# Hybrid attention, gated-MLP and mixture-of-experts block: small transfers, the order of the gate's halves and the last modulation half

**Profiler page.** The page is one execution under the profiler, slowest core; times in us unless marked ns, Lnnn a source line. Parts: engine busy times, 40 slices in busy tenths (PEclk is TensorE's granted clock), DMA queues, the critical chain, the costliest instruction groups (busy, mean ns, idle before and its releaser), DMA issues.

```text
span 1462.6 us, 12044 instructions
## 1 busy us (share of the span) xinstructions
PE 1237.4 (85%) x4881; PEld 511.3 (35%) x4881; DVE 408.1 (28%) x735; ACT 170.5 (12%) x286; POOL 19.4 (1%) x62
## 2 busy tenths in 40 slices
PE   1798999985999799788999879799978899877974
PEld 1344355433444543222533223343222253222321
DVE  4333856787984600020001002001002000100104
ACT  2101122211101310000200000020000020000001
POOL 1000000000000000000000000000000000000001
PEclk9899899996999899999999999999999999999998
DMA  9789988862998499999999999999999999999992
GB/s 393 288 329 393 426 372 347 354 258 111 420 428 331 175 389 414 427 429 427 428 427 428 427 429 427 428 416 428 428 429 427 427 427 429 429 427 427 427 429 86
DMA packets 42598, 561.03 MB, mean 384 GB/s; under 512 B 5576, under 2 KB 6816, under 8 KB 8240
## 3 DMA queue, kind: packets, MB, share of 16 engines
q1 hardware_dynamic: 37456, 523.29, 85.0%
q0 software_dynamic: 2576, 35.65, 5.8%
q10 hardware_dynamic: 2512, 1.31, 0.3%
HBM read 558.10 MB, written 2.10 MB: 383 GB/s over the span
## 4 chain that ended last, share of the span: by engine, by line
PE 46%; DMA 43%; DVE 8%; ACT 1%; issue 1%; ACTq 0%; DVEq 0%
DMA ring<-in_w_up 36%; PE ps L1409 14%; PE ps L1227 10%; PE ps L1434 6%; PE ps L1181 6%; PE ps L1370 5%; DMA Z<-in_w_spatial 3%; DVE ring L721 2%; DMA ring<-in_w_down 2%; DMA ring<-in_w_ada 1%; PE ps L1383 1%; PE ps L1157 1%; DMA ring<-in_w_gmlp 1%; DVE ring L717 1%; PE ps L1207 1%
## 5 line engine op out<-in xcount | busy, mean ns | idle before, releaser
L1409 PE MATMUL ps<-ring,X 128*64 128x512 f32 x2048 | 462.7, 600 | 98.2 <-DMA ring<-in_w_up 47.0
L1409 PEld LDWEIGHTS ps<-ring,X 128*64 128x64 f32 x2048 | 140.6, 137 | 416.4 <-issue 249.7
L1434 PE MATMUL ps<-ring,bias_rows 128*64 128x512 f32 x1024 | 228.9, 599 | 13.1 <-DMA ring<-in_w_down 9.3
L1060 DVE TENSOR_TENSOR mod_rows<-mod_rows,ps 128x512 f32<-128x512 f32 x16 | 11.0, 688 | 811.1 <-ACT mod_rows L566 811.1
L1227 PE MATMUL ps<-ring,T 128*128 128x512 f32 x512 | 224.2, 599 | 5.9 <-DMA ring<-in_w_gmlp 3.6
L1227 PEld LDWEIGHTS ps<-ring,T 128*128 128x128 f32 x512 | 97.9, 192 | 128.9 <-issue 121.2
L1434 PEld LDWEIGHTS ps<-ring,bias_rows 128*64 128x64 f32 x1024 | 70.8, 137 | 158.5 <-issue 134.4
L721 DVE SCALAR_TENSOR_TENSOR ring<-ring,vec_cols 128x1024 f32<-128x1024 f32 x88 | 113.1, 1285 | 3.1
L1181 PE MATMUL ps<-ring,T 128*128 128x512 f32 x192 | 91.0, 637 | 5.3 <-ACT T L423 5.3
L1370 PE MATMUL ps<-gain_rows,Z 128*128 128x256 f32 x256 | 68.1, 419 | 1.6 <-DVE gain_rows L1028 1.6
L566 ACT ACTIVATE mod_rows<-ps 128x512 f32<-128x512 f32 x16 | 9.6, 597 | 505.3 <-PE ps L1409 505.3
(11 more groups left out here) (224 smaller groups left out, 489.5 us busy)
## 6 DMA issues: line engine op xcount, KB each, us to landing
ring<-in_w_gate SPq DMA_DIRECT2D x64, 2048.0 KB, 23.0
ring<-in_w_up SPq DMA_DIRECT2D x64, 2048.0 KB, 24.1
ring<-in_w_down SPq DMA_DIRECT2D x64, 2048.0 KB, 25.6
ring<-in_w_ada SPq DMA_DIRECT2D x48, 2048.0 KB, 16.2
ring<-in_w_gmlp POOLq DMA_DIRECT2D x8, 2048.0 KB, 13.1
ring<-in_w_out POOLq DMA_DIRECT2D x8, 2048.0 KB, 11.7
ring<-in_w_qkv SPq DMA_DIRECT2D x8, 1536.0 KB, 8.6
X<-in_x SPq DMA_DIRECT2D x2, 1024.0 KB, 6.2
```

Source lines behind the costliest of these rows:

```text
L1409: ins = M.matmul(ps[64 * h:64 * h + 64, q % 2, :], xT[:, k, BLK * m:BLK * m + BLK], ada_slot(s)[:, j, CH * h:CH * h + CH], start=(k == 0), ...
L1434: ins = M.matmul(ps[64 * r:64 * r + 64, 5 + cc, :], w, down_slot(s)[:, j, 1024 * h + CH * cc:1024 * h + CH * cc + CH], start=(k == 0), sto ...
```

**Starting point.**

| | before |
|---|---|
| median of 3 runs (lowest to highest) | 1467.05 us (1462.52 to 1467.14) |
| profiled execution, its own time | 1464.31 us |
| span of the profiled execution | 1462.6 us |
| busy: TensorE, VectorE, ScalarE, GpSimd | 1237.4, 408.1, 170.5, 19.4 us |
| read from memory | 558.10 MB, 383 GB/s over the span |

**Task.**

```python
mod = silu(c) @ w_ada + b_ada                       # 2048 -> 6 x 2048
sh1, sc1, gt1, sh2, sc2, gt2 = split(mod, 6)
a = rms_norm(x, g_mix_pre) * (1 + sc1) + sh1
z = a @ w_in                                        # 2048 -> 3584: q 1024, k 256, v 256, u 1024, gate's v 1024
y_attn = window_attention(rope(q), rope(k), v, sink)
vf = gelu(z_v); vf = (vf - mean) * rsqrt(var + EPS) * gmlp_norm_g      # per head of 128
mixed = einsum('hpq,bcqhd->bcphd', w_spatial, vf) + b_spatial
y_gmlp = gelu(z_u) * mixed
mix = concat([rms_norm(y_attn, g_group[:1024]), rms_norm(y_gmlp, g_group[1024:])]) @ w_out
h = x + gt1 * rms_norm(mix, g_mix_post)
f = rms_norm(h, g_ffn_pre) * (1 + sc2) + sh2
# router: best of 4 groups, best 2 of its 4 experts; 16 experts of 2048 -> 1024 -> 2048
y = sum over experts of (silu(f @ w_gate) * (f @ w_up) * weight) @ w_down
out = h + gt2 * rms_norm(y, g_ffn_post)
```

**Patch.**

- The small vectors come as one transfer of ready columns (the arrangement is made where the weights are laid out); the positions, the sink, the transposed `w_spatial`, the gains and the router's parts are loaded from GpSimd's queue. Their transposes on TensorE go away.
- In quarters 1 to 3 VectorE makes `sc1` as well as `sh1`.
- The projections of the gate take v's two chunks first and u's last (`CHUNK_AT`), in other banks (`CHUNK_BANK`). The norm of v, the mixing and the gating are placed earlier in VectorE's, ScalarE's and TensorE's order; `b_spatial` is added on ScalarE. The transposes of y stand between half projections and go to another buffer (`yT`).
- The order of the modulation's halves is changed (GT2 last). Its last half is made by 32 matmuls on TensorE after the output projection, with a sum over four row groups, instead of on VectorE.

```diff
-SC1, SH1, GT1, GT2, SH2, SC2 = range(6)
+SC1, SH1, GT1, SH2, SC2, GT2 = range(6)
...
+CHUNK_AT = {3: O_G, 4: O_G + CH, 5: O_U, 6: O_U + CH}
+CHUNK_BANK = {3: 4, 4: 0, 5: 0, 6: 4, 7: 0, 8: 4, 9: 0, 10: 4}
...
+            pool.dma_start(pos_i[:], positions).then_inc(angle_in, 16)
+            pool.dma_start(sink_b[:], sink[0:1, :].broadcast_to([P, HEADS])).then_inc(late_in, 16)
+            for t in range(TT):
+                pool.wait_ge(normed[t], 1)
+            pool.dma_start(wsT.rearrange("p h q -> p (h q)"), w_spatial_T).then_inc(late_in, 16)
+            pool.dma_start(gain_v, gmlp_g.rearrange("a h d -> a (h d)").broadcast_to([P, HEADS * HD])).then_inc(late_in, 16)
+            pool.dma_start(router_b[:, 0:GROUPS], b_rg[0:1, :].broadcast_to([P, GROUPS])).then_inc(late_in, 16)
+            pool.dma_start(router_b[:, GROUPS:], b_re.rearrange("a g e -> a (g e)").broadcast_to([P, E])).then_inc(late_in, 16)
+            pool.dma_start(w_router[:], w_rt.rearrange("(p k) e -> p k e", k=KC)).then_inc(late_in, 16)
...
-            act.dma_start(vec_rows[0:16, :], c.rearrange("a (k p) -> (a k) p", p=P)).then_inc(c_in, 16)
-            act.dma_start(vec_rows[16:32, :], g_group.rearrange("a (k p) -> (a k) p", p=P)).then_inc(vec_in, 16)
-            act.dma_start(vec_rows[32:40, :], b_spatial[0]).then_inc(vec_in, 16)
-            act.dma_start(vec_rows[40:56, :], b_ada[0, D:2 * D].rearrange("(k p) -> k p", p=P)).then_inc(vec_in, 16)
-            act.dma_start(vec_rows[56:72, :], b_ada[0, 0:D].rearrange("(k p) -> k p", p=P)).then_inc(vec_in, 16)
-            act.dma_start(vec_rows[72:88, :], g_mix_pre.rearrange("a (k p) -> (a k) p", p=P)).then_inc(vec_in, 16)
-            act.wait_ge(c_in, 16)
-            nc.scalar.activation(vec_rows[0:16, :], vec_rows[0:16, :], ACT.Silu).then_inc(c_silu, 1)
-            act.dma_start(w_sp, w_spatial[0].rearrange("h p q -> p h q")).then_inc(sp_in, 16)
+            act.dma_start(vec_cols[:], columns).then_inc(cols_in, 16)
+            act.wait_ge(cols_in, 16)
+            nc.scalar.activation(vec_cols[:, 0:16], vec_cols[:, 0:16], ACT.Silu).then_inc(c_silu, 1)
...
@@ -698,8 +718,10 @@
                     V.tensor_copy(to, src).then_inc(t_out[0], 1)
 
             for q in range(1, QUARTERS):
-                sh1_products(q, 2)
-                sh1_products(q, 3)
+                for half in range(2):
+                    quarter_products(q, sh1_sum, 2, half)
+                for half in range(2):
+                    quarter_products(q, sc1_sum, 0, half)
                 cols1(q)
...
-            scores(1)
-            products(6, range(3, 4))
-            products(7, range(3))
-            probs_out(1)
-
-            dve.wait_ge(y_square, 2)
-            ch.link(rsqrt_mean(stats[:, 52:54], stats[:, 48:50], 1024))
-            for t in range(TT):
-                ins = V.tensor_scalar(zv[:, t, 0:1024], zv[:, t, 0:1024], stats[:, 52 + t:53 + t], None, ALU.mult)
-            ins.then_inc(y_ready, 1)
-
-
-            products(7, range(3, 4))
...
-                ins.then_inc(gated, 1)
+                    V.tensor_tensor(v, v, gain_v[:, CH * (m - 3):CH * (m - 3) + CH], ALU.mult).then_inc(vn_ready, 1)
+
+            def gate(m):
+
+                for t in range(TT):
+                    dve.wait_ge(mixed_out, 2 * (m - 5) + t + 1)
+                    dve.wait_ge(z_out, 2 * m + t + 1)
+                    u = zv[:, t, CHUNK_AT[m]:CHUNK_AT[m] + CH]
...
+            norm_v(3)
+            products(5, range(3, 4))
+            products(6, range(1))
+            probs_out(0)
+            for n in range(2):
+                t_copy("q1", n, qT[:, 4 * n:4 * n + 4, :])
+            scores(1)
+            norm_v(4)
+            products(6, range(1, 4))
+            probs_out(1)
+
+            dve.wait_ge(y_square, 2)
+            ch.link(rsqrt_mean(stats[:, 52:54], stats[:, 48:50], 1024))
+            for t in range(TT):
+                ins = V.tensor_scalar(zv[:, t, 0:1024], zv[:, t, 0:1024], stats[:, 52 + t:53 + t], None, ALU.mult)
+            ins.then_inc(y_ready, 1)
+            gate(5)
             for n in range(4):
                 yT_copy(n)
-            dve.wait_ge(y_square, 4)
+            products(7, range(2))
+            gate(6)
+            dve.wait_ge(y_square, 6)
...
             parts_copy(1)
+            dve.wait_ge(slot_free[3], HALVES)
+            dve.wait_ge(bias_in, 16 * (HALVES - FIRST))
+            dve.wait_ge(gainrow_in, 16 * n_gained[LAST])
+            ch.link(V.tensor_tensor(last_rows, last_acc, bias_rows[:], ALU.add))
+            V.tensor_tensor(last_rows, last_rows, gain_rows[:], ALU.mult).then_inc(rows_ready, 1)
...
-            project(3)
+            def project(m, half):
+
+                lhs, bank = (T, CHUNK_BANK[m]) if m < WIN else (yT, CHUNK_BANK[m])
+                pe.wait_ge(chunk_in[half], 16 * (m + 1 - EARLY_CHUNKS))
+                for t in range(TT):
...
             attend(0)
             q_tile(1)
             scores(1)
-            pe.wait_ge(o_out, 1)
-            project(5)
-            widen(6)
+            both(5)
             attend(1)
-            pe.wait_ge(o_out, 2)
-            project(6)
-            widen(7)
-            pe.wait_ge(z_out, 2 * WIN)
             for n in range(4):
                 hh, t = n // 2, n % 2
                 pe.wait_ge(vn_ready, n + 1)
                 if n >= 2:
-                    pe.wait_ge(gated, n - 1)
+                    pe.wait_ge(mixed_out, n - 1)
+                else:
+                    pe.wait_ge(z_out, 11 + n)
                 for k in range(4):
                     h = 4 * hh + k
-                    ins = M.matmul(ps[:, W0B + n % 2, HD * k:HD * k + HD], wsT[:, h, :],
+                    ins = M.matmul(ps[:, n % 2, HD * k:HD * k + HD], wsT[:, h, :],
                                    zv[:, t, O_G + HD * h:O_G + HD * h + HD], start=True, stop=True)
                 ins.then_inc(mixed_done, 1)
-            for n in range(8):
-                if n % 4 == 0:
-                    pe.wait_ge(y_ready, 1 + n // 4)
-                base = 0 if n < 4 else O_U - 1024
-                transposes("yT", n, [zv[:, t, base + P * k:base + P * k + P] for k in (2 * n, 2 * n + 1) for t in range(TT)])
+            widen(6)
+
+            def y_tiles(part):
+                pe.wait_ge(y_ready, 1 + part)
+                base = 0 if part == 0 else O_U - 1024
+                for n in range(4 * part, 4 * part + 4):
+                    transposes("yT", n, [zv[:, t, base + P * k:base + P * k + P] for k in (2 * n, 2 * n + 1) for t in range(TT)])
+
+            project(6, 0)
+            y_tiles(0)
+            project(6, 1)
+            pe.wait_ge(t_out[0], (T_AT["yT", 3] + 2) // 2)
+            pe.wait_ge(t_out[1], (T_AT["yT", 3] + 1) // 2)
+            project(WIN, 0)
+            y_tiles(1)
             pe.wait_ge(t_out[0], (T_AT["yT", 7] + 2) // 2)
             pe.wait_ge(t_out[1], (T_AT["yT", 7] + 1) // 2)
-            project(WIN, 8)
-            project(WIN + 1, 9)
+            project(WIN, 1)
+            widen(7)
+            both(WIN + 1)
+            widen(8)
+            both(WIN + 2)
+            widen(9)
+            project(WIN + 3, 0)
             widen(10)
-            project(WIN + 2)
-            widen(11)
-            project(WIN + 3)
+            project(WIN + 3, 1)
             pe.sem_inc(slot_free[5], 1)
 
             pe.wait_ge(mod_in, 3 * 16)
             for j in range(4):
-                ins = M.transpose(ps[:, T0B + 1, 8 * j:8 * j + 8], mod_blocks[:, j:CH:4], ident[0:8, 0:8])
+                ins = M.transpose(ps[:, 0, 8 * j:8 * j + 8], mod_blocks[:, j:CH:4], ident[0:8, 0:8])
             ins.then_inc(cols_done, 1)
             pe.wait_ge(router_ready, 1)
-            M.matmul(ps[:, T0B + 1, 32:52], ones[:], shift_part, start=True, stop=True).then_inc(cols_done, 1)
-
+            M.matmul(ps[:, 0, 32:52], ones[:], shift_part, start=True, stop=True).then_inc(cols_done, 1)
+            for s in range(4):
+                pe.wait_ge(landed[s], 16 * HALVES)
+                for cc in range(2):
+                    for j in range(4):
...
             for t in range(TT):
                 pe.wait_ge(parts_ready, t + 1)
-                ins = M.matmul(ps[:, T0B, 64 + 20 * t:84 + 20 * t], logit_parts[:, t, :], fold[:, 0:GROUPS + E], start=True, stop=True)
+                ins = M.matmul(ps[:, W0B, 256 + 20 * t:276 + 20 * t], logit_parts[:, t, :], fold[:, 0:GROUPS + E], start=True, stop=True)
             ins.then_inc(logits_done, 1)
+
+            pe.wait_ge(rows_ready, LAST + 1 - FIRST)
+            pe.wait_ge(sel4_ready, 1)
+            for cc in range(2):
+                ins = M.matmul(last_acc[:, CH * cc:CH * cc + CH], sel4, last_rows[:, CH * cc:CH * cc + CH], start=True, stop=True)
...
```

More of the change, by code:

```diff
@@ L353, in _ @@
             for m in range(EARLY_CHUNKS, WIN):
+                if m == WIN - 1:
+                    pool.wait_ge(t_done, T_AT["s1", 3] + 1)
+                    ch.link(nc.gpsimd.memset(sel4, 0.0))
```

(118 more changed lines are left out.)

157 lines of the change are left out of this document (70 added, 87 removed).

**Predicted.** The experts' weights were taken to bound the kernel from 520 us on, and a chain through TensorE and VectorE before that. The terms 14 + 19 - 3 = 30 us gained gave 1437 us, range 1421 to 1452.

**Effect.** Change in run time: -0.92%.

| | before | after |
|---|---|---|
| median (lowest to highest), 4 runs each | 1465.84 us (1462.52 to 1467.14) | 1451.63 us (1450.98 to 1453.07) |
| ratio of after to before, 95% interval | | 0.9908 [0.9888, 0.9928] |
| profiled execution, its own time | 1464.31 us | 1451.94 us |
| its span | 1462.6 us | 1450.0 us |

The change gains 0.9%, 14 us. 1437 us was predicted, a gain of 30 us or 2%: the time lies at the upper edge of the range, and the gain is less than half of what was forecast.

The account below looks back on a forecast made before the run.

Parts of the forecast that it names:

- The start: Up to the first quarter's matmuls: they were to start near 39 us instead of 54.26, a gain of about 14 us.
- The quarters: Four steps before the projections: with VectorE making both vectors, four times 6.25 us, each takes about 27 to 30 us.
- The middle: From the attention's end to the last projection's end: 160 us instead of 179, a gain of about 19 us.
- Given back: After the last projection: 32 matmuls, about 7 us mostly under the norm of h, and two row operations, about 3 us.
- The experts: From 520 us on: weight bytes unchanged; their prefetch starts later, but about 28 us remain for 12 MB, just enough.

**Why the prediction was wrong: direction right, gain twice too large.**

The forecast was a gain of 30 us, made of 14 at the start, 19 in the middle and 3 given back. The measured one is 14 us by the medians and 12.6 us by the profiled spans. The main cause of the shortfall is that `sc1` was moved to VectorE in three of the first four quarters, where its work came behind VectorE's waits for pieces of `w_ada`. (A quarter is one of the four steps in which the modulation is made and TensorE adds its part to the q, k, v projection.) With that one part undone the changed kernel took 1435.8 us (ratio to the kernel before 0.9828 [0.9785, 0.9871], against 0.9908 [0.9888, 0.9928] for the whole change, so about 12 us less), and the first gather for the experts started 18.8 us sooner. The small transfers alone, without the rest, took the kernel to 1445.5 us (ratio 0.9891 [0.9856, 0.9926]), as much as the whole change.

**The start: right in its first half.** The first quarter's matmuls were forecast at 39 us and start at 38.4, against 54.3 before, since nothing waits for `w_spatial` and ScalarE isn't held up by issuing transfers. With the small transfers alone they start at 39.3, 15.0 us sooner than before, and the first gather starts 16.0 us sooner.

**The quarters: this step failed.** The prediction added up VectorE's work for both vectors (four times 6.25 us) and took 27 to 30 us a quarter, no more than the 30.0 before, with nothing for a wait. The work was sized rightly, 24.6 us, and the quarter that had its pieces in time took 27.2 us. The other two took 35.7 and 35.8. In those VectorE waited first, 5.8 and 8.7 us, for the pieces it multiplies. In the first of them the pieces were asked for in time, from 20.75 us on, but the transfers were at their limit (DMA share 0.98, 404 GB/s from 36 to 73 us). In the last they had been asked for late: SyncE asks in program order, and they stood behind a q, k, v piece whose slot TensorE leaves only at the end of its quarter. Before, waits of 4.5 and 5.0 us were there too, but they were followed by only 12.3 us of VectorE's work, which ended while TensorE was still multiplying. With 24.6 us behind it the loop became wait, load, both vectors, matmuls, one after the other, and TensorE stood idle for 8.0 and 9.3 us: its granted clock was 0.80 in the stretch from 36 to 73 us, against 0.95 with `sc1` on TensorE. In the last of these quarters it is the queue and not the work alone. This is shown by the kernel in which only the order of the requests was changed and VectorE kept both vectors: its fourth quarter started 9.7 us sooner, and it took 1440.1 us, ratio 0.9840 [0.9804, 0.9875], most of the way to the 0.9828 of taking `sc1` back. The other long quarter stayed at 35.9 us in it, and took 27.7 us with `sc1` back on TensorE: there the second vector's work behind the wait is the cost. Instead of 14 us there were 7.3 left at the fourth quarter (144.5 to 137.2). At the first projection 4.4 were left, since TensorE then waited 6.2 us for its first chunk instead of 3.6.

The page "DMA: Bandwidth & Descriptors" of the Trainium skill says, in "Queues, rings and completion order", that on each DMA engine descriptors are consumed in ring order. No run here tests this, and the loss lies one step ahead of the rings: the requests were issued only at 97.52 us, because the issuing engine waited until TensorE had left a slot.

**The middle: too large by about 4 us, with a wait it did not name.** From the normalising of the attention's output to the end of the projections the prediction took 160 us instead of 179; it was 164.4 (293.5 to 457.9). It counted TensorE's own work with some 14 us for mixing, y's transposes and waits, and took for granted that products and pieces would be there. VectorE, however, stood idle for 16.35 and 8.45 us in front of copies that waited for TensorE, with loaded products behind them in its order. The slots stayed full, the stream ran at 158 GB/s from 300 to 340 us, and the pieces then came late: TensorE waited 7.36 us, until 440.8, for the last widening. With the products of one half moved into these idle times TensorE's gap was gone and the stretch took 153.6 us instead of 164.4. So the prediction's 160 was more than the work needs, and it came within 4 us partly by luck. That kernel took 1440.6 us (ratio 0.9862 [0.9827, 0.9896]), and its first gather started 10.9 us sooner. With `sc1` back on TensorE as well the time was 1424.4 us, and the first gather started 29.5 us sooner, the sum of the two.

The page "Perfetto Trace Analysis" of the Trainium skill puts the ceiling of a single core's 16 DMA engines at about 435 GB/s (the note on HBM over 100% under "Engine Utilization"). The trace agrees: in its full stretches from 360 to 430 us the transfers ran at 425 to 430 GB/s. In this kernel that left no room to make up there for what had not been asked for from 300 to 340 us.

**Given back: 3 us forecast, 6.6 measured.** From the end of the projections to the gather it took 27.5 us instead of 20.9. The 7.0 us of the last half's matmuls were to lie under the norm of h, but before, the first tile's h was ready as the projections ended and its transposes began at once (476.5 us); now they stand behind the matmuls, until 465.8. The two row operations (1.23 us each) on the routing path were forecast. A kernel that formed h sooner, by making the router's columns earlier, got from 27.5 only to 26.7 us and took 1449.2 us (ratio 0.9901 [0.9865, 0.9938]), so the wait for these columns wasn't the main cause. That the matmuls are is read from the traces; no run leaves them out.

**The experts: right.** The later prefetch cost nothing: from the first gather to the end it was 965.9 us before and 964.6 after.

**What to carry to other kernels.**

Before work is moved to another engine, add to its duration the wait for its data: a load queue in program order with a slot that is freed late turns "less than the period" into wait plus work. The same happens where the transfers themselves are at their limit. Look for an in-order engine that stands idle with loaded work behind the instruction it waits at: here such a stretch stopped the stream and was paid for 100 us later. When everything behind one point takes the same time in every variant (here 962 to 966 us), compare variants by the start of that point and look for the loss only ahead of it.

**What the runs showed of the hardware.**

- In the kernel before, ScalarE issued four small transfers between 9 and 30 us, while large pieces were under way at 422 GB/s, and each issue took 4.5 to 6.6 us. Those in the first 9 us took 0.3 to 0.6 us each. From GpSimd, at 26 to 28.5 us and 405 GB/s, five took 0.53 to 0.55 us each. The 19 us on ScalarE were the issuing itself, not the landing; what holds it up is not shown. The timeline of the kernel before:

```profile
9.17 5.02 ACTq L397 DMA_DIRECT2D sink_b<-in_sink_logits  x1
14.22 4.48 ACTq L398 DMA_DIRECT2D router_b<-in_b_router_group  x1
23.24 6.58 ACTq L400 DMA_DIRECT2D w_router<-in_w_router  x1
```

and of the changed kernel:

```profile
25.90 0.53 POOL L354 DMA_DIRECT2D X<-in_w_spatial  x1 [19.66 <-ACT A L412]
28.00 0.54 POOL L358 DMA_DIRECT2D w_router<-in_w_router  x1
```

- An idle TensorE pays twice. After its gap of 7.36 us, which ended at 440.81 us, four matmuls of 128x512 took 3.37 us at a granted clock of 0.58 (440.8 to 444.2 us), against 1.72 us at 1.00 where they followed a projection without a gap. The ratio is near 2, that of the clock's two levels, 1.2 and 2.4 GHz.
